# Sampled attention: page rows turned in 32x32 blocks on VectorE, scores as 32x32-tiled products

## What was changed

The rows are no longer turned on TensorE. VectorE turns each 32x32 block of a page buffer by itself, straight from SBUF to SBUF (`latT`, `ropT`): 8 instructions of 128x1024 and 8 of 128x128 a step. The features of a block of 32 then lie in each of the four strips of 32 partitions, for the rows of that strip. So the scores become 32x32-tiled products: for each half, 9 blocks of features, 4 strips of partitions and 4 tokens, 144 products that contract 32 features over 128 columns, with the queries spread once to all strips and padded to 32 columns (`q4`); the four strips write four PSUM banks. The chunk copies on ScalarE and VectorE and GpSimd's regrouping go. ScalarE alone copies the turned weights, one maximum over all four banks takes the place of two, and `turn_p(t)` and `values(t)` now follow `score(t)` at once.

```diff
+        q4 = s.sb("as_q4", [P, CB + 1, NS, Q])
+        latT = s.sb("as_latT", [P, 2, 4, RH * CL])
+        ropT = s.sb("as_ropT", [P, 2, 4, RH * ROPE])
-        tp = s.ps("as_tp", [P, 3, BANK])
-        sc = s.ps("as_s", [P, 2, BANK])
+        sc = s.ps("as_s", [P, 4, BANK])
...
+        def spread(copy, blocks):
+            for y in blocks:
+                into, of = slice(Q * y, Q * y + Q), slice(0, Q)
+                for x in range(4):
+                    of = slice(Q * x, Q * x + Q)
+                    last = copy(q4[into, x:CB:4, :, 0:W], qlat[of].rearrange("p c (b h) -> p c b h", b=NS))
+                last = copy(q4[into, CB, :, 0:W], k.q0T[NOPE:QK].rearrange("p h b -> p b h"))
+            return last
...
@@ tensor
-                    nc.tensor.matmul(sc[:, half, :], qrb[:, q, :], cT[:, half, 0, :], start=True, stop=False, skip_group_check=True)
-                    for lc in range(2):
-                        for b4 in range(4):
-                            b = 4 * q + b4
-                            last = nc.tensor.matmul(sc[32 * b4:32 * b4 + W, half, :], qlat[:, lc, b * W:(b + 1) * W], cT[:, half, 1 + 4 * lc + b4, :],
-                                                    start=False, stop=(lc == 1), skip_group_check=True)
+                    for cj in range(CB + 1):
+                        for y in range(4):
+                            mine = slice(Q * y, Q * y + Q)
+                            for b4 in range(4):
+                                moving = tile_lat[mine, b4, :, cj * Q:(cj + 1) * Q] if cj < CB else tile_rop[mine, b4]
+                                last = nc.tensor.matmul(sc[Q * b4:Q * b4 + Q, y, half * HC:(half + 1) * HC], q4[mine, cj, 4 * q + b4, :], moving,
+                                                        start=(cj == 0), stop=(cj == CB))
...
+                new_token()
                 for t in range(STEPS):
-                    turn(t, 0)
-                    if t:
-                        turn_p(t - 1)
-                    else:
-                        new_token()
-                    turn(t, 1)
                     score(t, 0)
                     score(t, 1)
-                    if t:
-                        values(t - 1)
-                turn_p(STEPS - 1)
-                values(STEPS - 1)
+                    turn_p(t)
+                    values(t)
...
@@ vector
+                def turn(t, half):
+                    y = t % 3
+                    if half == 0:
+                        dve.wait_ge(pages[y], (t // 3 + 1) * (8 * 16))
                     if t:
+                        dve.wait_ge(scored, 2 * (t - 1) + half + 1)
+                    for b4 in range(4):
+                        nc.vector.transpose(latT[:, half, b4, :], lat[:, y, b4, half * RH * CL:(half + 1) * RH * CL])
+                        last = nc.vector.transpose(ropT[:, half, b4, :], rop[:, y, b4, half * RH * ROPE:(half + 1) * RH * ROPE])
+                    last.then_inc(turned, 1)
...
                 for t in range(STEPS):
-                    keep(t, 0)
+                    turn(t, 0)
+                    turn(t, 1)
                     if t:
-                        keep_p(t - 1)
                         total(t - 1)
+                        collect(t - 1)
                     dve.wait_ge(scored, 2 * t + 2)
+                    nc.vector.tensor_reduce(mh[:], sc[:, :, 0:R * Q], AX_XY, ALU.max).then_inc(halfmax, 1)
...
@@ scalar
+                    for half in range(2):
+                        last = nc.scalar.copy(pT[:, RH * half:RH * (half + 1), :], pp[:, RH * half:RH * (half + 1), :])
+                    last.then_inc(p_kept, 1)
```

More of the change, by code:

```diff
@@ L24 @@
 AX_X = mybir.AxisListType.X
+AX_XY = mybir.AxisListType.XY
 P = 128
@@ L1924, in attend_sample @@
     W = HEADS
+    Q = 32
+    CB = CL // Q
+    RH = R // 2
+    HC = RH * Q
     with k.scope() as s:
@@ L1928, in attend_sample @@
         qrb = s.sb("as_qrb", [P, 2, P])
+        q4 = s.sb("as_q4", [P, CB + 1, NS, Q])
         lat = s.sb("as_lat", [P, 3, 4, R * CL])
         rop = s.sb("as_rop", [P, 3, 4, R * ROPE])
-        ropq = s.sb("as_ropq", [P, 2, R, P])
         spare = lat[:, 2].rearrange("p b n -> p (b n)")
         wukT = spare[:, 0:KD * CL].rearrange("p (j n) -> p j n", j=KD)
-        cT = s.sb("as_cT", [P, 2, 9, BANK])
-        pr = s.sb("as_p", [P, 2 * BANK])
+        latT = s.sb("as_latT", [P, 2, 4, RH * CL])
+        ropT = s.sb("as_ropT", [P, 2, 4, RH * ROPE])
+        pr = s.sb("as_p", [P, R, 4, Q])
         pT = s.sb("as_pT", [P, R, P])
@@ L1938, in attend_sample @@
         m, nm, corr, rs = (s.sb(f"as_{n}", [P, 2, 2]) for n in ("m", "nm", "corr", "rs"))
-        mh = s.sb("as_mh", [P, 2])
+        mh = s.sb("as_mh", [P, 1])
         l = s.sb("as_l", [P, 2])
@@ L1944, in attend_sample @@
         gm, mix, og = (s.sb(f"as_{n}", [P, KD, NS]) for n in ("gm", "mix", "og"))
-        tp = s.ps("as_tp", [P, 3, BANK])
-        sc = s.ps("as_s", [P, 2, BANK])
+        sc = s.ps("as_s", [P, 4, BANK])
         pp = s.ps("as_pp", [P, R, P])
         vp = s.ps("as_v", [P, BANK])
-        scf = sc[:].rearrange("p a n -> p (a n)")
+        tw = sc[:, 2:4, :]
         ppf = pp[:].rearrange("p r n -> p (r n)")
@@ L1954, in attend_sample @@
             "wukT_made", "wukT_kept", "q_made", "q_kept", "new_made", "new_kept"))
-        q_cleared, regrouped = s.sem("as_q_cleared"), s.sem("as_regrouped")
-        turned, kept_a, kept_v, scored = (s.sem(f"as_{n}") for n in ("turned", "kept_a", "kept_v", "scored"))
+        q_cleared, q_spread_a, q_spread_v = s.sem("as_q_cleared"), s.sem("as_q_spread_a"), s.sem("as_q_spread_v")
+        turned, scored = s.sem("as_turned"), s.sem("as_scored")
         halfmax, maxed, negated, corred, expd = (s.sem(f"as_{n}") for n in ("halfmax", "maxed", "negated", "corred", "expd"))
-        p_turned, p_kept_a, p_kept_v, pv_done, acc_kept, l_step = (s.sem(f"as_{n}") for n in (
-            "p_turned", "p_kept_a", "p_kept_v", "pv_done", "acc_kept", "l_step"))
+        p_turned, p_kept, pv_done, acc_kept = (s.sem(f"as_{n}") for n in (
+            "p_turned", "p_kept", "pv_done", "acc_kept"))
         fin_v, fin_p, stored = (s.sem(f"as_fin_{n}") for n in ("v", "p", "stored"))
@@ L1976, in _ @@
             def _(pool):
[L1977 to L1982, removed]
                 for t in range(STEPS):
-                    if t:
-                        regroup(t - 1)
                     if t == 2:
@@ L1995, in _ @@
                         nc.gpsimd.indirect_dma_start(out=rop[:, t % 3, b4, :], out_offset=None, in_=rop_rows, in_offset=at).then_inc(pages[t % 3], 16)
[L1996 to L2002, removed]
-                else:
-                    eng.wait_ge(kept_v, 4 * half + c // 2 + 1)
             @block.tensor
@@ L2012, in _ @@
                         j, c = 2 * u + x // 2, x % 2
-                        last = nc.tensor.transpose(tp[:, u % 2, x * P:(x + 1) * P], k.wuk[:, c, j * P:(j + 1) * P], k.ident[:])
+                        last = nc.tensor.transpose(tw[:, u % 2, x * P:(x + 1) * P], k.wuk[:, c, j * P:(j + 1) * P], k.ident[:])
                     last.then_inc(wukT_made, 1)
@@ L2039, in new_token @@
                     last.then_inc(new_made, 1)
[L2041 to L2058, removed]
@@ L2060, in score @@
                 def score(t, half):
                     q = t % 2
-                    pe.wait_ge(kept_a, 10 * t + 5 * half + 5)
-                    pe.wait_ge(kept_v, 8 * t + 4 * half + 4)
-                    if t:
-                        pe.wait_ge(expd, t)
-                    else:
-                        pe.wait_ge(new_kept, 1)
-                    nc.tensor.matmul(sc[:, half, :], qrb[:, q, :], cT[:, half, 0, :], start=True, stop=False, skip_group_check=True)
-                    for lc in range(2):
-                        for b4 in range(4):
-                            b = 4 * q + b4
-                            last = nc.tensor.matmul(sc[32 * b4:32 * b4 + W, half, :], qlat[:, lc, b * W:(b + 1) * W], cT[:, half, 1 + 4 * lc + b4, :],
-                                                    start=False, stop=(lc == 1), skip_group_check=True)
+                    pe.wait_ge(turned, 2 * t + half + 1)
@@ new lines, in score @@
+                    if half == 0:
+                        if t:
+                            pe.wait_ge(expd, t)
+                        else:
+                            pe.wait_ge(new_kept, 1)
+                            pe.wait_ge(q_spread_a, 1)
+                            pe.wait_ge(q_spread_v, 1)
+                    tile_lat = latT[:, half].rearrange("p b (r c) -> p b r c", r=RH)
+                    tile_rop = ropT[:, half].rearrange("p b (r c) -> p b r c", r=RH)
+                    for cj in range(CB + 1):
[5 more added lines that the diff above has]
+                                                        start=(cj == 0), stop=(cj == CB))
@@ L2078, in turn_p @@
                     if t:
-                        pe.wait_ge(p_kept_a, t)
```

(63 more changed lines are left out.)

## What the kernel has to compute

```python
def mla_sample(q_nope, q_rope, c_new, kr_new, w_uk, w_uv, cache_kv_latent, cache_k_rope, page_table):
    q_lat = jnp.einsum('bshn,chn->bshc', q_nope, w_uk).astype(f32)   # 8 tokens x 16 heads x 256
    def page_step(carry, pages):
        m, l, acc = carry
        c = cache_kv_latent[pages].astype(f32)     # 8 x 128 x 256
        kr = cache_k_rope[pages].astype(f32)       # 8 x 128 x 32
        s = (jnp.einsum('bshc,bpc->bshp', q_lat, c) + jnp.einsum('bshr,bpr->bshp', qr, kr)) * MLA_SCALE
        m_new = jnp.maximum(m, s.max(-1))
        corr = jnp.exp(m - m_new)
        p = jnp.exp(s - m_new[..., None])
        return (m_new, l * corr + p.sum(-1), acc * corr[..., None] + jnp.einsum('bshp,bpc->bshc', p, c)), None
    ...
```

## Baseline

| what | us |
|---|---|
| median of 3 runs | 2644.51 (2638.78 to 2644.97) |
| span of the profiled execution | 2634.8 |
| busy over the span: TensorE, VectorE, ScalarE, GpSimd | 2423.4, 1170.0, 857.8, 659.4 |
| page loop, from the first page turn (1662.06) to the end of the last merge of `acc` (1965.04) | 303.0, or 18.9 a step |
| 1800 to 1820 of the loop, busy: TensorE, VectorE, ScalarE, GpSimd | 20.00, 9.89, 8.50, 9.86 |
| the same stretch: granted clock, share of the DMA engines, GB/s | 1.00, 0.72, 272 |

### One profiled run, no edit

How to read it: one execution, slowest core, us unless ns; L and a number is a source line. 1 busy time by engine, 2 the same in 40 slices (tenths; PEclk the granted TensorE clock), 3 DMA queues, 4 the chain that set the end, 5 groups by cost and what they waited for, 6 DMA issues and landing times. The chain is left out here.

```text
span 2634.8 us, 48106 instructions
## 1 busy us (share of the span) xinstructions
PE 2423.4 (92%) x19566; PEld 1899.0 (72%) x19566; DVE 1170.0 (44%) x2273; ACT 857.8 (33%) x1783; POOL 659.4 (25%) x705
## 2 busy tenths in 40 slices
PE   6999999999799999699999998899989959999991
PEld 5999999999688888445666665666653538888871
DVE  6375664332257776335555555444442441111115
ACT  5157741141123232225455554344421111111112
POOL 0220000011145555133333331444420120010103
PEclk9999999999789999799999999899999969999996
DMA  4572233334344533310000000767636038999876
GB/s 144 167 241 72 89 104 105 112 127 142 104 131 114 150 96 95 113 45 25 26 25 26 25 25 20 274 238 279 242 120 226 33 119 287 320 329 319 320 278 218
DMA packets 184202, 390.22 MB, mean 148 GB/s; under 512 B 35489, under 2 KB 127045, under 8 KB 163118
## 3 DMA queue, kind: packets, MB, share of 16 engines
q1 hardware_dynamic: 148509, 236.82, 27.3%
q0 software_dynamic: 35504, 150.71, 15.7%
HBM read 306.54 MB, written 89.85 MB: 150 GB/s over the span
## 5 line engine op out<-in xcount | busy, mean ns | idle before, releaser
L136 PE MATMUL pi_acc<-hT_hi,pi_w_hi 128*128 128x352 f32 (+1 forms) x1152 | 378.3, 328 | 0.0
L136 PE MATMUL pi_acc<-hT_lo,pi_w_hi 128*128 128x352 f32 (+1 forms) x1152 | 371.3, 322 | 0.0
L136 PE MATMUL pi_acc<-hT_hi,pi_w_lo 128*128 128x352 f32 (+1 forms) x1152 | 371.3, 322 | 0.0
L136 PEld LDWEIGHTS pi_acc<-hT_hi,pi_w_hi 128*128 128x128 f32 x1152 | 217.2, 189 | 4.0 <-issue 3.8
L136 PEld LDWEIGHTS pi_acc<-hT_lo,pi_w_hi 128*128 128x128 f32 x1152 | 217.0, 188 | 4.0 <-issue 3.8
L136 PEld LDWEIGHTS pi_acc<-hT_hi,pi_w_lo 128*128 128x128 f32 x1152 | 216.9, 188 | 0.0
L1657 PE MATMUL at_sc<-at_keyT,at_qT 96*128 96x512 f32 (+5 forms) x480 | 161.1, 443 | 3.2 <-POOL at_qT L1587 2.3
L1913 ACT ACTIVATE at_p<-at_sc,at_nm 16x16 f32<-16x16 f32 (+5 forms) x144 | 100.7, 699 | 155.4 <-DVE at_nm L1776 154.3
L2704 PEld LDWEIGHTS ex_gu<-ex_xT,wg 128*128 128x128 f32 x1056 | 132.8, 201 | 19.7 <-issue 19.7
L1774 DVE TENSOR_REDUCE at_mx<-at_sc 16x1 f32<-16x16 f32 (+5 forms) x144 | 101.3, 704 | 95.8 <-PE at_sc L1661 94.8
L2429 PE MATMUL po_acc<-po_w,po_mix 128*128 128x512 f32 (+1 forms) x288 | 128.5, 600 | 10.3 <-DMA po_w<-w_out 10.3
(11 more groups left out here) (498 smaller groups left out, 4624.2 us busy)
## 6 DMA issues: line engine op xcount, KB each, us to landing
wg<-w_gate SPq DMA_DIRECT2D x33, 1024.0 KB, 6.0
wu<-w_up SPq DMA_DIRECT2D x33, 1024.0 KB, 8.2
wd<-w_down SPq DMA_DIRECT2D x33, 1024.0 KB, 8.6
pi_piece<-w_in SPq DMA_DIRECT2D x64, 384.0 KB, 3.4
expert_out<-pi_zero POOLq DMA_DIRECT2D x33, 512.0 KB, 12.0
expert_out<-ex_y SPq DMA_DIRECT2D x33, 512.0 KB, 8.6
projT<-pi_xr POOLq DMA_DIRECT2D x24, 524.0 KB, 3.2
convT<-pi_yn POOLq DMA_DIRECT2D x24, 512.0 KB, 2.9
```

Source lines behind the costliest of these rows:

```text
L136: last = nc.tensor.matmul(out, lhs[a], rhs[b], start=(start and i == 0), stop=(stop and i == 2))
```

## Measured

Run time went up by 7.7%.

The changed kernel takes 2846.43 us (median of 4 runs, 2844.57 to 2849.5), the kernel before 2643.49 us (4 runs). The ratio of after to before is 1.0775, 95% interval 1.076 to 1.079: slower by 203 us. The span of the profiled execution is 2847.7 us.

The account below looks back on a forecast made before the run. TensorE bounded the page loop; VectorE was to become the other long engine. Branches of about 16.4 and 16 us gave 16.3 a step against 18.9, 42 us less over 16 steps, partly given back: 2609 us, range 2575 to 2685.

Parts of the forecast that it names:

- 6 us of scores: Page loop, TensorE: the scores term of a step's branch through exponential and values, from an estimate of 5 to 7 us.
- 1.9 us of maximum: Page loop, end of a step: maximum and small steps after the scores, 1.9 us, counted in both branches.
- Records can be issued about that fast, at least in a burst: TensorE scores: 32 narrow new-token products started within 0.37 us, under 12 ns apart, taken as a possible issue pace.
- The lower clock: TensorE in the page loop: lower granted clock through new idle gaps, said to cost less than the 2770 us case.
- VectorE's turn of the rows: Page loop, VectorE: 1.1 to 1.4 us per 1024 elements, so 11 to 12.5 us of turning a step.
- The branch through exponential, weights and values: Page loop: exponential 1.1, weights turned 1.04, copied 1.2, values 3.64, with handovers 8 us; then scores 6, maximum 1.9: 16.
- The other side: TensorE scores: only four tiles overlap or issue no faster; scores 16 us, step 27, about 2770 us; slower overall 0.32.
- its 16.3 us against 18.9 us a step: Page loop: predicted step against the step before, over 16 steps 42 us less, some given back by filling the pipeline.

## Afterwards

### Why the prediction was wrong

**The main cause.** The change makes the scores out of so many small products that TensorE runs out of instructions. A step has 288 score products in float32, 576 records with as many weight loads, and 1,296 product and weight-load instructions in all where it had 360. They arrive in packets of 256: while pages were being gathered two blocks began 6.2 us apart, without gathers 3.5 us. All 55 stops of TensorE in the scores, 122.9 us together, came where the instructions fetched so far were used up, and ended 1.2 to 1.6 us after the next packet had arrived. With a quarter of the columns and the same count of products the kernel took 2841.1 us against 2846.43, so the arithmetic is not the limit; with half the score products at twice the columns each it took 2696.35 us, and the stops fell from 122.9 to 35.9 us.

The step of the loop adds up so: the prediction had 6 us of scores, 8 us from the negated maximum to the next scores and 1.9 us of maximum, 16 us; measured, on average, were 19.4, 10.6 and 1.5 us, 31.5 us against the 31.3 us between negated maxima. Nearly all of the miss is the scores.

**"Records can be issued about that fast, at least in a burst", so 5 to 7 us of scores a step.** The prediction read the pace of a short burst of records as the pace of a whole step's scores. This step failed. The scores of a step lasted 19.4 us on average: 11.7 us of work and 7.7 us of stops. The burst was real (32 narrow products in 0.37 us), and so was the overlap of the tiles: without gathers after the third step, 235 records took 3.23 us at full clock, 14 ns each. That alone would be 8 us for the 576 records of a step, over the estimate but near it. What the estimate left out is that a burst only shows how fast TensorE works off instructions that it already has. At 3.5 us for 256 instructions a record with its weight load arrives every 27 ns, beside gathers every 48 ns. In the profile before, TensorE had no stop of this kind in the page loop to show that limit: a step there had 360 instructions over 18.3 us, 51 ns each, against 14 ns at the pace of 256 in 3.5 us. The Trainium skill, "Runtime: NRT & Kernel Launch", section "Instruction fetch mechanics", says that instructions are refilled in blocks of 16 KiB, 256 instructions, by the engine's own DMA queue. The trace agrees: 16,384 bytes a packet on a queue of instructions, and bursts of 128 records with 128 weight loads. The same section of the Trainium skill adds that crossing a block is mostly hidden. Here the measurement decides: 122.9 us were not.

**The gathers.** The prediction gave the page gathers no part in the scores. They are released by the values of an earlier step, and the change puts the scores right behind the values, so the DMA engines are nearly fully busy just when the instructions are wanted. In one round beside them an instruction packet took 1.0 us, as in one without, but it started 3.7 us after the burst ahead of it had begun instead of 1.1. With the gathers left out after the third step the kernel took 2779.98 us, 66 us less.

**The lower clock.** The prediction named it as the smaller risk, and as a separate cost it is: with filler products on TensorE between the scores and the values, which brought the granted clock from 0.50 back to 1.00 before the weights were turned, the kernel took 2816.28 us, 30 us less, and the stops stayed at 122.7 us. But the clock fell from 1.00 to 0.50 in the first long stop of the scores, with fillers too, so the stops cost more than their own length: after it 128 records took 2.81 us, 22 ns each, against 14 ns at full clock.

**VectorE's turn of the rows: right.** The prediction estimated it at 11 to 12.5 us a step; it took 10.7. In the changed kernel it hides: VectorE waits 18.4 us a step for scores. It bounds only when the score products are halved; then raising the clock with fillers as well gained nothing (2699.5 against 2696.35 us), because TensorE waited 55.8 us for the turn, where it had waited 17.9.

**The branch through exponential, weights and values: too short, for the clock.** The prediction put it at 8 us, from the negated maximum to the next scores; it took 10.6 us on average and 10.1 in the step shown (1918.92 to 1929.02), with the values at 5.42 us instead of 3.64 and the turn of the weights at 1.97 instead of 1.04. With the fillers, which put both back (3.65 and 1.04 us in one step), it took 8.3 us on average.

**The other side.** The prediction's own way to a slower kernel had a step of 27 us and 2770 us, if tiles overlapped little or issue was no faster. The steps took 31.3 us, and 27.2 where no pages were gathered. That the 27 was met there is in part luck: it stood for 16 us of scores by slow work of the array, and the last step measured 15.1 us with 10.6 us of work and 4.5 of stops. Slow issue was the right half of that sentence, but as a matter of supply and not of the array, and the gathers made it worse than the prediction's rows could price.

**A smaller slip.** The prediction set its 16.3 us against 18.9 us a step, the whole loop over 16, with its start and end. Between negated maxima, as it counted its own, a step before took 18.3 us. Its sum was thus worth 32 us rather than 42, too little to explain the miss.

What stays open: why a packet starts only once the burst ahead of it has begun, what the 1.4 us between its arrival and the next burst are, and whether the changed order with half the score products could be arranged to hide the turn. None of these was tried.

### What to carry to other kernels

Count instructions, not only columns, before a product is cut into many small tiles: in the scores of this kernel a packet of 256 TensorE instructions came about every 3.5 us at best, so more than one float32 record per 27 ns over several packets outran the supply, however well the tiles overlapped. A short burst in a trace is no evidence for a long one; look for a stretch of many hundred instructions at that pace. Where small tiles are needed, widen what streams past each of them (here 256 columns for 128, with half the products, gave back 150 of 203 us), and keep heavy transfers out of that stretch.

### What was not expected of the hardware

Gathers delay TensorE's instructions: beside them at a DMA share near 1.0 the blocks of 256 instructions began 6.2 us apart, alone 3.5 us. Stops of this kind stand in the trace only as "issue", without a releaser. What gives them away is their even distance, which did not move when the work between them fell from 2.81 to 1.53 us, and a packet on the instruction queue that ended 1.2 to 1.6 us before each of them was over. The clock fell from 1.00 to 0.50 inside one such stop (0.71 in the window from 1903, 0.50 from 1904) and stood at 1.00 again only late in the value products, from 1928.
